# HGRN sample state updates: products over the 32 rows of four sequences, and one masked copy of the values a head

## The chip, the cores and the metric

One Trainium2 chip with 8 cores runs the same program on all of them; core c takes prompt sequence c and 16 of the 128 sample sequences. Times are device microseconds of the slowest core. Within a core, TensorE (PE), VectorE (DVE), ScalarE (ACT) and GpSimd (POOL) run their own instruction streams and meet at semaphores; SyncE (SP) and POOL issue DMAs.

## The reference, cut to what matters

The layer has an mLSTM group and an HGRN2 group of heads. The HGRN2 group has 8 heads with keys and values of 128 each. For the sample half of the batch, each of 128 sequences brings a state and is advanced by 8 tokens, which are one chunk of the recurrence:

```
kd = kc * jnp.exp(b[:, :, -1:] - b)
S_new = jnp.exp(b[:, :, -1])[..., None] * S + jnp.einsum('bhsk,bhsv->bhkv', kd, vc)
```

So for each sequence and head the state, 128 x 128, gets the sum over the sequence's own 8 tokens of key times value, and a decay per key. The new states are an output of the program (`s_S`), as are the outputs of the tokens.

## The kernel before, in words

A core works in two passes: pass 0 over the first 1024 prompt tokens, pass 1 over the other 1024 and the 128 sample tokens (16 sequences of 8). Each pass has three stages, `hgrn`, `mlstm` and `fin` (the output projection), and every stage ends at a barrier of all engines. The change touches the `hgrn` stage of pass 1 alone, which runs from about 590 to 853 us of the span.

In that stage an outer loop runs over the 8 heads h, an inner one over 8 steps s, one for each block of 128 prompt tokens. The order of each engine is written out by hand. At a step TensorE makes scores (L739, L740), sometimes transposes of keys (L718), then "fillers", dense products over the input (L663) that belong to the next head or to the mLSTM group, then the outputs of the block (L754, L758, L762). VectorE at each step updates the prompt's state (L1632), masks the scores (L1621) and then does what the step's branch names. Head 7 has fewer fillers, since there is no next head.

The 128 sample tokens stand on the 128 partitions, 8 in a row for a sequence. The state update of head h for 16 sequences is made in four quarters q4 of 4 sequences. `hs_v` (VectorE, L1669) writes `Vp`, 128 x (4 x 128): the values, repeated for 4 sequences, each copy multiplied by a column of the 0/1 mask `bm16`, so that only the 8 rows of one sequence stay. `hs_update` (TensorE, L782) multiplies the transposed keys of all 128 tokens with `Vp` into one PSUM bank of 512 columns: 4 sequences' sums. `hs_add` (VectorE, L1676) adds the bank to the state tiles `Sst`, and `hs_decay` (POOL, L1904) multiplies by the decay. SP stores the state and loads that of the next head (L2090, L2095); ScalarE casts it for TensorE (L1148), which reads it in `hs_out` at the head's end (L776).

`Vp` has two buffers for the four quarters. Quarters 0 and 1 are masked at step 7 of head h; quarters 2 and 3 only when the product of quarter 0 or 1 has been made, between the adds at step 0 of head h+1. TensorE runs quarters 0 and 1 at step 0 of head h+1, quarters 2 and 3 at step 1. For head 7 all four quarters come after `gate_sums`, one behind the other, followed by three dense products of the mLSTM group (`zo`, L663) and the transposes of the head's outputs (`tr_o`, L726); POOL then makes the last normed outputs (L1897) and the last two decays (L1904), and the barrier follows. PSUM banks are taken from a ring (four banks during the heads, three after them); a product waits until the reader of the bank's last content is done.

## Time and profile before

| what | value |
|---|---|
| median of 3 runs | 1151.72 us (1150.07 to 1188.4) |
| the profiled execution | 1155.72 us; span of its slowest core 1154.1 us |
| spans of its cores | 1137.6 to 1154.1 us |
| PE busy, share of the span | 923.5 us, 80% |
| DVE busy | 651.8 us, 56% |
| POOL busy | 378.9 us, 33% |
| `hgrn` of pass 1 | about 590 to 853 us |
| L1669, the masked values | 32 instructions, 0.68 us median |
| L782, the products | 32 instructions of 512 columns |

The profiled execution is one of several and lies 4.0 us above the median of the timed ones. A matmul's duration in a row contains its way through the array, so the distance between the starts of two is what the engine spends on one; the clock that TensorE was granted has two levels, 1.0 being 2.4 GHz and 0.50 being 1.2 GHz.

### The profile page before, as it was taken

To read this page: it belongs to the slowest core of one execution; us is meant where nothing else is said; L and a number is where in the kernel's file an instruction comes from. 1 tells how busy PE (TensorE), PEld (TensorE's weight loads), DVE (VectorE), ACT (ScalarE), POOL (GpSimd) and SP (SyncE) were. 2 spreads that over 40 slices of the span, in tenths; PEclk is the share of its full clock that TensorE was granted. 3 is DMA by queue.
4 is the path that set the end of the run, shared out by engine and by line. 5 is a ranking of instruction groups with operands and counts; after the bars stand their busy time and mean duration, and the time that the engine had idled before them with its cause. 6 is when DMAs were issued, how large, how long until landed. Compare 5 with 4: busy or idle time off the path is not lost.

```text
span 1154.1 us, 22307 instructions; the slowest of 8 cores (1137.6 to 1154.1 us)
## 1 busy us (share of the span) xinstructions
PE 923.5 (80%) x5354; PEld 502.0 (43%) x5354; DVE 651.8 (56%) x1514; ACT 524.9 (45%) x1062; POOL 378.9 (33%) x456
## 2 busy tenths in 40 slices
PE   3999888887688887879988888987855876876697
PEld 1446444444244443434555545554523544543242
DVE  4333655654266765463367666766344787878234
ACT  3544655554454441445565665565434433332032
POOL 5012332332114455111133344443323365555200
PEclk9898999997889997999999999998776989888887
DMA  9281222222059322632624455433314744322933
GB/s 210 42 173 32 44 37 38 38 37 38 1 73 150 53 43 105 220 115 94 110 43 92 111 112 111 94 70 86 77 44 94 162 125 120 107 86 79 165 115 141
DMA packets 78807, 106.36 MB, mean 92 GB/s; under 512 B 4731, under 2 KB 63739, under 8 KB 78558
## 3 DMA queue, kind: packets, MB, share of 16 engines
q0 software_dynamic: 16960, 39.85, 22.2%
q1 hardware_dynamic: 61726, 65.08, 17.7%
q8 instruction: 53, 0.87, 0.3%
q14 instruction: 68, 0.56, 0.2%
HBM read 117.78 MB, written 26.98 MB: 125 GB/s over the span
## 4 chain that ended last, share of the span: by engine, by line
PE 50%; DVE 17%; issue 14%; ACT 7%; DMA 6%; POOLq 2%; POOL 2%; DVEq 2%; ACTq 0%; SPq 0%
PE bank L663 21%; PE bank L648 6%; PE bank L709 4%; DMA s_wr<-w_seq 3%; PE bank L758 3%; PE bank L695 2%; POOLq L315 2%; DVE s_AC L1575 2%; PE bank L469 1%; PE bank L739 1%; PE bank L740 1%; DVE s_t1t L1460 1%; DVE s_SG L1632 1%; DVE s_xnT L1301 1%; DVE s_w L1443 1%
## 5 line engine op out<-in xcount | busy, mean ns | idle before, releaser
L663 PE MATMUL bank<-s_xnT,s_wr 128*128 128x384 bf16 (+1 forms) x1920 | 418.1, 369 | 42.1 <-DVE s_Cst L1499 13.4
L663 PEld LDWEIGHTS bank<-s_xnT,s_wr 128*128 128x128 bf16 x1920 | 186.2, 103 | 209.0 <-issue 87.5
L1632 DVE SCALAR_TENSOR_TENSOR s_SG<-s_SG,s_Rt,bank 128x128 f32<-128x128 f32 x128 | 44.1, 345 | 152.2 <-PE bank L740 138.1
L1110 ACT ACTIVATE s_Stt<-s_SG,s_Rt 128x128 f32<-128x128 f32 x120 | 47.8, 399 | 164.4 <-DVE s_SG L1632 162.2
L1886 POOL TENSOR_TENSOR s_SQ<-s_Oh 128x384 bf16<-128x384 f32 (+1 forms) x40 | 38.8, 969 | 163.1 <-ACT s_Oh L1122 157.4
L1839 POOL DMA_DIRECT2D s_wr<-w_seq x60 | 35.4, 590 | 119.3 <-PE bank L663 76.1
L1897 POOL TENSOR_TENSOR s_On<-s_Oh,s_ssh 128x384 bf16<-128x384 f32 (+1 forms) x40 | 41.8, 1060 | 97.6 <-ACT s_ssh L1135 65.1
L1244 ACT ACTIVATE s_junk<-s_Y 128x512 bf16<-128x512 f32 x34 | 21.4, 630 | 109.8 <-DVE s_Y L1786 108.7
L758 PE MATMUL bank<-s_Stt,s_QMf 128*128 128x128 f32 x240 | 57.6, 324 | 14.5 <-ACT s_Stt L1110 13.8
L1877 POOL TENSOR_TENSOR s_QMf<-s_QS,s_A 128x512 f32<-128x512 bf16 (+2 forms) x40 | 44.9, 1136 | 67.0 <-ACT s_Rt L1065 48.8
L967 ACT ACTIVATE s_Cd<-s_CF,s_DECb 128x257 bf16<-128x257 f32 x60 | 30.8, 513 | 71.9 <-DVE s_CF L1407 71.4
L1575 DVE TENSOR_TENSOR_SCAN s_AC<-s_msk,s_A 128x384 f32<-128x384 bf16 (+1 forms) x40 | 44.2, 1139 | 31.9 <-ACT s_A L1052 31.5
L1999 POOL TENSOR_TENSOR s_XA<-s_t1t,s_zb 128x768 bf16<-128x768 f32 (+1 forms) x20 | 37.1, 1855 | 72.4 <-DVE s_t1t L1465 54.1
L709 PE MATMUL bank<-s_wr,s_xnT 128*128 128x512 bf16 x272 | 59.0, 379 | 0.0
L695 PE MATMUL bank<-s_XA,s_dg 128*128 128x512 bf16 (+2 forms) x160 | 40.7, 384 | 21.2 <-ACT s_QS L1034 21.2
L758 PEld LDWEIGHTS bank<-s_Stt,s_QMf 128*128 128x128 f32 x240 | 38.9, 204 | 30.0 <-issue 25.1
L1621 DVE TENSOR_TENSOR s_ATsb<-bank,s_cmask 128x128 bf16<-128x128 f32 x128 | 36.3, 284 | 24.9 <-PE bank L740 24.7
L754 PE MATMUL bank<-s_vtok,s_ATsb 128*128 128x128 bf16 x128 | 29.0, 227 | 26.0 <-DVE s_ATsb L1621 25.9
L1407 DVE SCALAR_TENSOR_TENSOR s_CF<-s_CF,s_DECb,bank 128x257 f32<-128x257 f32 x64 | 30.7, 480 | 33.7 <-PE bank L533 32.0
L1786 DVE TENSOR_TENSOR s_Y<-bank,s_Y 128x512 f32<-128x512 f32 x34 | 22.7, 686 | 44.6 <-POOLq L315 21.3
L648 PE MATMUL bank<-s_woA,s_mixB 128*128 128x512 bf16 x136 | 36.1, 418 | 11.0 <-DVE s_Y L1786 10.1
L709 PEld LDWEIGHTS bank<-s_wr,s_xnT 128*128 128x128 bf16 x272 | 26.6, 98 | 32.0
(266 smaller groups left out, 1952.2 us busy)
## 6 DMA issues: line engine op xcount, KB each, us to landing
s_wr<-w_seq POOLq DMA_DIRECT2D x60, 512.0 KB, 6.2
s_Y<-x SPq DMA_DIRECT2D x17, 512.0 KB, 8.4
y<-s_Y SPq DMA_DIRECT2D x17, 512.0 KB, 2.7
s_Sst<-sS SPq DMA_DIRECT2D x16, 512.0 KB, 5.5
sSo<-s_Sst SPq DMA_DIRECT2D x16, 512.0 KB, 3.9
s_Cst<-sC SPq DMA_DIRECT2D x16, 512.0 KB, 4.1
sCo<-s_Cst SPq DMA_DIRECT2D x16, 512.0 KB, 3.3
s_xtO<-x SPq DMA_DIRECT2D x9, 512.0 KB, 4.7
```

The source lines that it names most:

```text
L648: m = e.matmul(banks[b][:, :], lhsT=src_[:, kc % 8, i * 128:(i + 1) * 128], rhs=wo[:, (kc + 8) % 16, :], start=kc == 0, stop=kc == 15)
L663: m = e.matmul(banks[b][:, 0:n], lhsT=wr[:, slot, k, :], rhs=xnT[:, k, c0:c0 + n], start=k == 0, stop=k == 7)
L695: m = e.matmul(banks[b][:, 0:n], lhsT=dg[kc % 2][:, j, :], rhs=XA[:, kc, c0 + j + 1:c0 + j + 1 + n], start=j == 0, stop=j == 3)
L709: m = e.matmul(banks[b][:, :], lhsT=xnT[:, k, i * 128:(i + 1) * 128], rhs=wr[:, s0_:s0_ + 4, k, :], start=k == 0, stop=k == 7)
L758: m = e.matmul(banks[bo][:, oc], lhsT=QMf[h % 2][:, cs], rhs=Stt[i % 2][:], start=False, stop=True)
L1110: e.activation(func=AF.Copy, out=Stt[i % 2][:], in_=SG[:, h, :], scale=Rt[h % 2][:, i:i + 1]).then_inc(*a_tile.up(p, h, i, "St"))
L1575: e.tensor_tensor_scan(out=AC[:, c0:c0 + n], data0=msk64[:, c0:c0 + n], data1=A3[:, c0:c0 + n], initial=0.0, op0=ALU.mult, op1=ALU.add).th ...
L1632: e.scalar_tensor_tensor(out=SG[:, h, :], in0=SG[:, h, :], scalar=Rt[h % 2][:, i:i + 1], in1=banks[ringU.of("u", p, h, i)][:, 0:128], op0= ...
L1877: e.tensor_tensor(out=QMf[h % 2][:, c0:c0 + n], in0=QS[:, c0:c0 + n], in1=A3[:, c0:c0 + n], op=ALU.mult).then_inc(*g_chain.up(p, h, "QMf", u))
L1886: e.tensor_tensor(out=SQ[:, 0:t1 - t0, :], in0=Oh[:, o:o + t1 - t0, :], in1=Oh[:, o:o + t1 - t0, :], op=ALU.mult).then_inc(*g_post.up(p, h ...
L1897: e.tensor_tensor(out=On[u % 2][:, 0:t1 - t0, :], in0=Oh[:, o:o + t1 - t0, :], in1=ssh[:, h % 2, t0:t1].unsqueeze(2).to_broadcast([128, t1 ...
L1999: e.tensor_tensor(out=XA[:, 2 * h:2 * h + 2, c0:c0 + n], in0=t1t[:].rearrange("p c n -> p (c n)")[:, 0:2 * n].rearrange("p (c n) -> p c n" ...
```

## The change

A second mask, `bm4` (128 x 4), is made once at the start from `bm16`: column j is 1 on the rows of the sequences 4 r + j for every r. One `hs_v` a head then writes one `Vp`: on every row the values stand in one of the four copies, that of the row's place within its group of four sequences. Rows 32 q4 to 32 q4 + 31 hold the four sequences of quarter q4, so `hs_update` takes these 32 rows of keys and of `Vp` and contracts over 32 instead of 128. The bank's content is the same as before. `Vp` has one buffer; the second one's place is filled by a larger `spare`, with which nearly all other tiles lie 64 bytes higher (the two masks are rounded up to that).

```diff
-            Vp1 = sb("Vp1", [128, 4, 128], BF16, s3)
-            sb("spare", [128, 128], F32, s3)
+            sb("spare", [128, 378], F32, s3)
-            Vp = [sb("Vp0", [128, 4, 128], BF16, s3), Vp1]
+            Vp = sb("Vp", [128, 4, 128], BF16, s3)
             def hs_update(h, q4):
                 b = hbank(ringD, ("hu", h, q4), v_hs, h, "S", q4)
-                e.wait_ge(*v_hs.at(h, "Vp", q4))
-                e.matmul(banks[b][:, :], lhsT=KMT[h % 2][:, 8, :], rhs=Vp[q4 % 2][:].rearrange("p b v -> p (b v)"), start=True, stop=True
+                e.wait_ge(*v_hs.at(h, "Vp"))
+                rows = slice(32 * q4, 32 * q4 + 32)
+                e.matmul(banks[b][:, :], lhsT=KMT[h % 2][rows, 8, :], rhs=Vp[rows].rearrange("p b v -> p (b v)"), start=True, stop=True
                          ).then_inc(*p_hs.up(h, "u", q4))
...
                 e.wait_ge(*v_const.at("bm16"))
+                e.tensor_reduce(out=bm4f[:], in_=bm16f[:].rearrange("p (r j) -> p j r", j=4), axis=AX.X, op=ALU.add).then_inc(*v_const.up("bm4f"))
+                e.wait_ge(*v_const.at("bm4f"))
+                e.tensor_copy(out=bm4[:], in_=bm4f[:])
...
-            def hs_v(h, q4):
-                if q4 > 1:
-                    e.wait_ge(*p_hs.at(h, "u", q4 - 2))
-                elif h > 0:
-                    e.wait_ge(*p_hs.at(h - 1, "u", q4 + 2))
-                e.tensor_tensor(out=Vp[q4 % 2][:], in0=vtok[:, 8, h * 128:(h + 1) * 128].unsqueeze(1).to_broadcast([128, 4, 128]),
-                                in1=bm16[:, 4 * q4:4 * q4 + 4].unsqueeze(2).to_broadcast([128, 4, 128]), op=ALU.mult).then_inc(*v_hs.up(h, "Vp", q4))
+            def hs_v(h):
+                if h > 0:
+                    e.wait_ge(*p_hs.at(h - 1, "u", 3))
+                e.tensor_tensor(out=Vp[:], in0=vtok[:, 8, h * 128:(h + 1) * 128].unsqueeze(1).to_broadcast([128, 4, 128]),
+                                in1=bm4[:, 0:4].unsqueeze(2).to_broadcast([128, 4, 128]), op=ALU.mult).then_inc(*v_hs.up(h, "Vp"))
...
                             for q4 in (2 * s, 2 * s + 1):
                                 hs_add(h - 1, q4)
-                                if s == 0:
-                                    hs_v(h - 1, q4 + 2)
...
                             if p == 1:
-                                hs_v(h, 0)
-                                hs_v(h, 1)
+                                hs_v(h)
                                 squares(p, h, 1)
...
                     for q4 in range(4):
                         hs_add(7, q4)
-                        if q4 < 2:
-                            hs_v(7, q4 + 2)
```

The order on VectorE from the end of step 7 of head 6 to step 1 of head 7, before (the same instructions stand there for the earlier heads):

```order
L1669 TENSOR_TENSOR s_Vp<-s_vtok,s_bm 128x512 [waits p_hs] x2
L1640 TENSOR_REDUCE s_ssh<-s_SQ 128x3 [waits g_post]
L1632 SCALAR_TENSOR_TENSOR s_SG<-s_SG,s_Rt,bank 128x128 [waits p_tile,a_chain,a_tile,v_tile]
L1621 TENSOR_TENSOR s_ATsb<-bank,s_cmask 128x128 [waits p_tile]
L1676 TENSOR_TENSOR s_Sst<-s_Sst,bank 128x512 [waits a_hs,p_hs]
L1669 TENSOR_TENSOR s_Vp<-s_vtok,s_bm 128x512 [waits p_hs]
L1676 TENSOR_TENSOR s_Sst<-s_Sst,bank 128x512 [waits a_hs,p_hs]
L1669 TENSOR_TENSOR s_Vp<-s_vtok,s_bm 128x512 [waits p_hs]
L1640 TENSOR_REDUCE s_ssh<-s_SQ 128x3 [waits g_post]
L1632 SCALAR_TENSOR_TENSOR s_SG<-s_SG,s_Rt,bank 128x128 [waits p_tile,a_chain,a_tile,g_const]
L1621 TENSOR_TENSOR s_ATsb<-bank,s_cmask 128x128 [waits p_tile]
L1676 TENSOR_TENSOR s_Sst<-s_Sst,bank 128x512 [waits a_hs,p_hs] x2
```

and with the change, where L1672 is the masked values, L1645 the sum of squares, L1637 the prompt's state, L1626 the mask of the scores and L1679 the add:

```order
L1672 TENSOR_TENSOR s_Vp<-s_vtok,s_bm 128x512 [waits p_hs]
L1645 TENSOR_REDUCE s_ssh<-s_SQ 128x3 [waits g_post]
L1637 SCALAR_TENSOR_TENSOR s_SG<-s_SG,s_Rt,bank 128x128 [waits p_tile,a_chain,a_tile,v_tile]
L1626 TENSOR_TENSOR s_ATsb<-bank,s_cmask 128x128 [waits p_tile]
L1679 TENSOR_TENSOR s_Sst<-s_Sst,bank 128x512 [waits a_hs,p_hs] x2
L1645 TENSOR_REDUCE s_ssh<-s_SQ 128x3 [waits g_post]
L1637 SCALAR_TENSOR_TENSOR s_SG<-s_SG,s_Rt,bank 128x128 [waits p_tile,a_chain,a_tile,g_const]
L1626 TENSOR_TENSOR s_ATsb<-bank,s_cmask 128x128 [waits p_tile]
L1679 TENSOR_TENSOR s_Sst<-s_Sst,bank 128x512 [waits a_hs,p_hs] x2
```

One masking is left at step 7, and the two between the adds are gone; the sum of squares follows the second add directly. VectorE at the end of the stage, from the last sum of squares of head 7 on, before:

```order
L1640 TENSOR_REDUCE s_ssh<-s_SQ 128x3 [waits g_post]
L1676 TENSOR_TENSOR s_Sst<-s_Sst,bank 128x512 [waits a_hs,p_hs]
L1669 TENSOR_TENSOR s_Vp<-s_vtok,s_bm 128x512 [waits p_hs]
L1676 TENSOR_TENSOR s_Sst<-s_Sst,bank 128x512 [waits a_hs,p_hs]
L1669 TENSOR_TENSOR s_Vp<-s_vtok,s_bm 128x512 [waits p_hs]
L1676 TENSOR_TENSOR s_Sst<-s_Sst,bank 128x512 [waits a_hs,p_hs] x2
L1646 SCALAR_TENSOR_TENSOR s_mixB<-bank,s_hncol,s_ZS 128x384 [waits p_post,a_chain] x3
```

and with the change:

```order
L1637 SCALAR_TENSOR_TENSOR s_SG<-s_SG,s_Rt,bank 128x128 [waits p_tile,a_chain,a_tile,v_tile]
L1645 TENSOR_REDUCE s_ssh<-s_SQ 128x3 [waits g_post]
L1679 TENSOR_TENSOR s_Sst<-s_Sst,bank 128x512 [waits a_hs,p_hs] x4
L1651 SCALAR_TENSOR_TENSOR s_mixB<-bank,s_hncol,s_ZS 128x384 [waits p_post,a_chain] x3
```

The four adds follow each other. TensorE's order is the same in both kernels.

## Rows read from the trace of the kernel before

**Rows 1.** The page: span, and busy time, share and instructions by engine.

```profile
span 1154.1 us, 22307 instructions; the slowest of 8 cores (1137.6 to 1154.1 us)
...
PE 923.5 (80%) x5354; PEld 502.0 (43%) x5354; DVE 651.8 (56%) x1514; ACT 524.9 (45%) x1062; POOL 378.9 (33%) x456
```

**Rows 2.** Who waited for whom, TensorE, 590 to 862 us: total, times, longest.

```profile
PE bank L782 <- DVE s_Vp L1669: 3.2, 3, 1.3
```

**Rows 3.** Groups of VectorE, 600 to 850 us: busy, mean ns, idle before.

```profile
L1669 DVE TENSOR_TENSOR s_Vp<-s_vtok,s_bm 128x512 bf16<-128x512 bf16 x28 | 21.1, 773 | 0.0
```

**Rows 4.** Timeline, step 0 of head 2: start, us, engine, instruction, idle before.

```profile
631.18 0.37 ACT L1092 ACTIVATE s_xcT<-bank,s_cbcol 128x128 bf16<-128x128 f32 x1
631.66 1.10 PEld L663 LDWEIGHTS bank<-s_xnT,s_wr 128*128 128x128 bf16 x8 [0.33 <-issue]
...
633.32 0.22 PE L762 MATMUL bank<-s_vtok,s_KMT 128*128 128x128 bf16 x1
633.47 0.22 PE L739 MATMUL bank<-s_QM,s_KM 128*64 128x64 bf16 x1
633.62 0.20 PE L740 MATMUL bank<-s_QM,s_KM 128*128 128x64 bf16 x1
633.66 0.33 PE L718 MATMUL bank<-s_identb,s_KM 128*128 128x128 bf16 x3
633.83 0.59 PE L782 MATMUL bank<-s_Vp,s_KMT 128*128 128x512 bf16 x2
634.26 1.46 PE L663 MATMUL bank<-s_xnT,s_wr 128*128 128x384 bf16 x8
```

**Rows 5.** Timeline, steps 0 and 1 of head 7.

```profile
801.36 0.82 POOL L1886 TENSOR_TENSOR s_SQ<-s_Oh 128x384 bf16<-128x384 f32 x1 [6.12 <-ACT s_Oh L1122]
801.62 1.11 DVE L1669 TENSOR_TENSOR s_Vp<-s_vtok,s_bm 128x512 bf16<-128x512 bf16 x1
802.65 0.54 DVE L1640 TENSOR_REDUCE s_ssh<-s_SQ 128x3 f32<-128x384 bf16 x1
802.88 0.38 PE L782 MATMUL bank<-s_Vp,s_KMT 128*128 128x512 bf16 x1 [1.07 <-DVE s_Vp L1669]
803.57 1.27 DVE L1676 TENSOR_TENSOR s_Sst<-s_Sst,bank 128x512 f32<-128x512 f32 x2
803.79 0.22 PE L754 MATMUL bank<-s_vtok,s_ATsb 128*128 128x128 bf16 x1 [0.54 <-DVE s_ATsb L1621]
805.09 4.16 PE L663 MATMUL bank<-s_xnT,s_wr 128*128 128x384 bf16 x16
811.76 0.59 POOL L1839 DMA_DIRECT2D s_wr<-w_seq  x1 [7.28 <-PE bank L663]
```

**Rows 6.** Windows, head 7: busy of PE, PEld, DVE, ACT, POOL; granted clock; DMA.

```profile
805.00:807.00 2.00, 2.00 (x9) 0.97 (x9) 0.55 (x2) 0.40 (x1) 0.00 (x0) 0.50 0.70 217
```

**Rows 7.** The chain of waits in head 7: start, us, what.

```profile
814.36 5.23 DMA sSo<-s_Sst
819.64 4.39 DMA s_Sst<-sS
```

**Rows 8.** Timeline, end of the stage.

```profile
838.49 0.69 DVE L1676 TENSOR_TENSOR s_Sst<-s_Sst,bank 128x512 f32<-128x512 f32 x1 [7.69 <-PE bank L782]
840.29 0.69 DVE L1669 TENSOR_TENSOR s_Vp<-s_vtok,s_bm 128x512 bf16<-128x512 bf16 x1
841.13 0.38 PE L782 MATMUL bank<-s_Vp,s_KMT 128*128 128x512 bf16 x1 [0.82 <-DVE s_Vp L1669]
841.36 5.74 PE L663 MATMUL bank<-s_xnT,s_wr 128*128 128x384 bf16 x24
846.94 0.33 PE L726 MATMUL bank<-s_identb,s_On 128*128 128x128 bf16 x3
847.42 0.83 POOL L1897 TENSOR_TENSOR s_On<-s_Oh,s_ssh 128x384 bf16<-128x384 f32 x1 [12.77 <-PE bank L726]
```

**Rows 9.** Weight loads at the step from products over 4 rows to 128.

```profile
879.33 0.13 PEld L511 LDWEIGHTS bank<-s_wr,s_XA 128*128 128x128 bf16 x2 [0.17 <-issue]
```

More of the change, by code:

```diff
@@ L135, in build_program @@
         bm16 = sb("bm16", [128, 16], BF16)
+        bm4f = sb("bm4f", [128, 4], F32)
+        bm4 = sb("bm4", [128, 4], BF16)
         msk64 = sb("msk64", [128, 1152], BF16)
```

## The prediction, as made before the changed kernel ran

> **What bounds the kernel now.** I read the page first. The span is 1154.1 us, and TensorE is busy for 923.5 of them, VectorE for 651.8 [rows 1]. The profiled execution took 1155.72 us, so 1.6 us lie around the span; it stands 4.0 us above the median of 1151.72. TensorE is the engine to ask first, and a change that mostly relieves VectorE is worth what VectorE makes TensorE wait.
>
> Second, the groups of VectorE: in 600 to 850 us the masked values take 21.1 us in 28 instructions, 773 ns each [rows 3]; with the first four the stage has 32. The change drops 24 of the 32, so some 18 us of VectorE work. Third, the waits of TensorE: over the whole stage it waited for the masked values three times, 3.2 us in all, the longest 1.3 [rows 2]. 29 of the 32 masks were ready before the product came to them. That is the gap between 18 and 3. Fourth, the timeline, to see where the three waits lie: one in head 7 at 802.88, 1.07 us [rows 5], the others at the end of the stage, the last at 841.13, 0.82 us [rows 8]. In heads 1 to 6 TensorE is not held by VectorE around the products: fillers (L663) and outputs follow the products directly [rows 4].
>
> **The change part by part.**
>
> The masks of step 7 (two become one, for each head): nothing. TensorE then is in the fillers and the head's outputs, and the next thing VectorE does for it waits for scores that TensorE has yet to make. The two new instructions for `bm4` at the start run while VectorE waits for the first input tile; nothing, and the most they could cost is their own length, under 1 us for two narrow instructions, since a masking of 512 columns takes 0.69 [rows 8]. The 64 bytes by which tiles move: nothing.
>
> Heads 1 to 6, the masks between the adds: two of some 0.6 and 1.1 us are gone from VectorE. Behind them stand the sum of squares and the next update and mask, and TensorE's scores that release these come from its own chain [rows 4]. I put it at nothing. The cover is the fillers between the products and the next output.
>
> Head 7 has almost no fillers, and there the mask is on the path. Before: the second mask ends at about 802.65, the sum of squares runs to about 803.1, then update and score mask, and TensorE's output starts at 803.79 [rows 5]. With the masks gone both adds end before 801.62, where the second mask began, but the sum of squares must wait for POOL's squares, which end at 801.36 + 0.82 = 802.18 [rows 5]. So it starts at 802.22 rather than 802.65, and everything behind it comes 0.43 us earlier. The removed wait of 1.07 us is thus worth 0.43 only: what is late next is POOL. This shift reaches the end: the fillers at 805.09 follow, POOL's weight load at 811.76 waits for them, behind it the decay, the store of 5.23 us and the load of 4.39 us of the states, which head 7's last outputs need [rows 5, 7]. Sum: -0.43 us.
>
> End of the stage: before, products 3 and 4 wait for their masks, the fourth runs at 841.13, the three dense products start at 841.36, and then the transposes at 846.94 and POOL's last work at 847.42, which waited for TensorE and holds the barrier [rows 8]. After: the first add starts at 838.49 as before and takes 0.69; two adds in a row take 1.27 [rows 5], so one follows the other by 0.60. The fourth product needs the bank of the first add: 838.49 + 0.69 + 0.15 = 839.33, where 0.15 is what lies between the end of the last mask, 840.29 + 0.69 = 840.98, and the product at 841.13 [rows 8]. The first dense product needs the bank of the second add: 839.09 + 0.69 + 0.15 = 839.93. So it starts 841.36 - 839.93 = 1.43 us earlier. Sum: -1.43 us. What holds it next is the second add.
>
> The products over 32 rows. A pair now takes 0.43 of TensorE: from 633.83 to the next start at 634.26 [rows 4], 0.22 for one of 512 columns. No row shows one of this form. The ends: they could run beside each other, since they use other rows of the array and other banks: 0.22 less a pair. Or they gain nothing and the array has to change its shape before and after them. The nearest rows for that are L739, whose 64 columns of output differ from its neighbours': L762 of 128 columns to L739 takes 0.15 where its columns are 0.05, and L739 of 64 columns to L740 takes 0.15 where they are 0.03, against 0.04 from L740 to L718 [rows 4]. So 0.10 in and 0.12 out: 0.22 more a pair. Between -0.22 and +0.22 I take 0. It is nearest to both: the switch is in the rows, and the use of different rows by neighbours is what the form of the product adds. Only heads 1 to 6 count, 12 pairs; in head 7 and at the end TensorE waits for VectorE around them anyway. Of the 12, those of step 0 are followed by a filler whose second half waited for ScalarE's L1092 (631.18 + 0.37, then the weight load at 631.66, where the engine's row shows 0.33 of idle time) [rows 4]: TensorE itself loses 0.13 there, so a gain of such a pair is lost in that wait, and a loss is lessened by 0.13. Bounds: 6 x -0.22 = -1.3 us, and 12 x 0.22 - 6 x 0.13 = +1.9 us; taken 0.
>
> The Trainium skill bears on both ends. "TensorE: Matmul & The Clock Gate", section "Measured speedup vs the span model", has four products over 32 rows each and 512 columns run 3.07 times as fast as one after the other; by it alone the sum would be 1.3 us lower. "TensorEngine Tiling (Array Packing)", section "Key Properties", says that changing the tiling mode drains the engine, which speaks against the change; the distances at L739 agree with it, and by it alone the sum would be 1.9 us higher. No row yet shows either for 32 rows.
>
> Sum: -0.43 - 1.43 + 0 = -1.9 us. Against the profiled execution that is 1153.8 us; against the median, 1149.8 us.
>
> **The rivals.**
>
> A. The forecast, removed waits of 1.9 us and a pair that costs what it did: 1149.8 us, chance 0.45.
>
> B. Pairs overlap at no price for the switch: the mechanism is that 32 rows of the array work while 32 others do; -1.3 more, 1148.5 us. The skill's first page above is its source; against it stand the distances at L739. Chance 0.13.
>
> C. The clock. After the waits of head 7 the granted clock is 0.50 in 805 to 807 us, the lower level of 1.2 GHz [rows 6]: 16 fillers take 4.16 us there, where 8 take 1.46 at full clock [rows 4, 5], thus 16 take 2.76. The dense products at the end take 5.58 us (841.36 to 846.94) [rows 8] where 24 at that pace take 3 x 1.30 = 3.9. If the shorter waits leave the clock up in both places, 1.4 and 1.7 us come on top: 1149.8 - 3.1 = 1146.7 us. Against it: most of the waiting around them stays. Chance 0.14.
>
> D. Slower than before: entering and leaving the 32-row form costs more than at L739 and nothing overlaps. The place is steps 0 and 1 of heads 1 to 6. At a price c for each pair the loss is 12 c - 6 x 0.13; it eats the 1.9 us when c is over 0.22. The next dearer row is the way back from products over 4 rows, where the weight load stood idle for 0.17 us at the lower clock [rows 9]; with as much on the way in, c = 0.33 and the loss is 3.2 us: 1149.8 + 3.2 = 1153.0 us. For it: two drains for each pair are certain if they exist, and each pair is alone. Chance 0.2.
>
> E. Nothing comes out: the waits removed come back elsewhere, as behind POOL's squares or in the exchange of the states, whose store and load together are 9.6 us and vary with the other transfers [rows 7]. 1151.7 us. Chance 0.08.
>
> **How the numbers follow.** The likeliest is A, 1149.8 us. Low end: all gains, 1151.72 - 1.9 - 1.3 - 3.1 = 1145.4, less the 1.65 us by which the lowest run before lies under the median: 1143.8. High end: case D, 1153.0; the profiled execution shows that one can lie 4 us over the median, and I take 3 of them, 1156. Range 1144 to 1156 us. A measurement of this kernel tells 2%, 23 us, from no change. No case above comes near: for 23 us slower a pair would have to cost 2.1 us more, and VectorE's 18 us would all have to be on the path to make it 2% faster, and would still fall short. Within 2%: 0.97; faster 0.015; slower 0.015.
>
> **What would show it right or wrong.** VectorE's masked values are 8 instead of 32 and its busy time falls by some 18 us while the span falls by about 2. The wait of L782's successor for the masked values is gone, and the output after it in head 7 waits for the score mask still, with VectorE waiting for POOL's squares. At the end of the stage the first dense product starts about 1.5 us after the first add. In heads 1 to 6 the distance from the first product of a pair to the filler is 0.43 us; 0.22 would speak for B, over 0.6 for D. A clock of 1.0 just behind the products of head 7 would speak for C. The prediction would be wrong if the period of a head, from one start of the head's first scores to the next, changed by more than 0.3 us, or if the stage's savings of 1.9 us were not in the time at which the barrier falls.

## The result and the profile after

The changed kernel takes 1147.13 us (median of 20 runs) against 1153.33 for the one before (20 runs): ratio 0.996, 95% interval 0.9948 to 0.9973, thus 3.1 to 6.0 us faster. Four of the 20 executions before and one of the 20 after were in the chip's slower state; ratio and interval leave them out, and the medians of the others are 1151.65 and 1147.03 us. Run again without a change it came to 1144.94 us, ratio 0.9932 (0.9904 to 0.9961). The forecast was a gain of 1.9 us: the time is inside the range and within 2%, but the gain was forecast too small.

The page of the changed kernel, then the group of the masked values on VectorE in 600 to 850 us (the page shows core 2, its slowest; all other rows below are of core 4 where they name no other):

```profile
span 1149.7 us, 22263 instructions; the slowest of 8 cores (1128.8 to 1149.7 us)
...
PE 917.4 (80%) x5354; PEld 499.4 (43%) x5354; DVE 640.2 (56%) x1492; ACT 525.3 (46%) x1062; POOL 375.0 (33%) x456
```

```profile
L1672 DVE TENSOR_TENSOR s_Vp<-s_vtok,s_bm 128x512 bf16<-128x512 bf16 x7 | 4.8, 680 | 0.0
```

Against [rows 1, 3] there are 22 fewer instructions on VectorE and one masking a head, 680 ns instead of 773. The same stretch as a window (busy time of PE, PEld, DVE, ACT and POOL, granted clock, DMA share, GB/s), before and after:

```profile
600.00:850.00 250.00, 207.75 (x1402) 127.05 (x1401) 155.89 (x373) 134.60 (x271) 97.57 (x91) 0.92 0.40 89
```

```profile
600.00:850.00 250.00, 203.91 (x1403) 124.46 (x1402) 141.29 (x352) 136.28 (x274) 97.26 (x99) 0.93 0.41 94
```

VectorE loses 14.6 us of busy time in the stage. What TensorE waited for, 590 to 862 us (total, times, longest), before and after:

```profile
PE bank L754 <- DVE s_ATsb L1621: 8.7, 15, 0.9
```

```profile
PE bank L755 <- DVE s_ATsb L1626: 10.7, 16, 1.4
...
PE bank L784 <- DVE s_Sst L1679: 1.0, 1, 1.0
```

The three waits for masked values [rows 2] are gone, 3.2 us in all. In their place one wait for the first add has come, 1.0 us, and the waits for the masked scores grew by 2.0 us, from 8.7 to 10.7. Step 1 of head 2, which answers to the pair of [rows 4] (that pair is of step 1 too; only the first two of those rows are of step 0):

```profile
633.12 0.33 PE L719 MATMUL bank<-s_identb,s_KM 128*128 128x128 bf16 x3
...
633.38 0.39 PE L784 MATMUL bank<-s_Vp,s_KMT 32*128 32x512 bf16 x2
...
633.70 1.47 PE L664 MATMUL bank<-s_xnT,s_wr 128*128 128x384 bf16 x8
```

Two 512-column products together take 0.39 us where one alone takes 0.37 or 0.38: they start at the same time. From them to the filler it is 0.32 us (before 0.43), and from the last transpose to them 0.15 (before 0.06); the changed kernel's 0.32 and 0.15 hold for every pair of heads 1 to 6 on all cores. Head 7, step 1, as [rows 5], and the window behind it, as [rows 6]:

```profile
801.24 0.82 POOL L1884 TENSOR_TENSOR s_SQ<-s_Oh 128x384 bf16<-128x384 f32 x1 [6.12 <-ACT s_Oh L1124]
801.35 0.61 PE L784 MATMUL bank<-s_Vp,s_KMT 32*128 32x512 bf16 x2
...
802.24 0.56 DVE L1645 TENSOR_REDUCE s_ssh<-s_SQ 128x3 f32<-128x384 bf16 x1 [1.25 <-POOL s_SQ L1884]
...
803.39 0.22 PE L755 MATMUL bank<-s_vtok,s_ATsb 128*128 128x128 bf16 x1 [1.43 <-DVE s_ATsb L1626]
```

```profile
804.50:806.50 2.00, 2.00 (x8) 0.97 (x9) 0.55 (x2) 0.40 (x1) 0.00 (x0) 0.50 0.82 227
```

The products no longer wait for masked values, the output behind them waits for 1.43 us instead of 0.54, and the clock still falls to 0.50. This one pair does not start together: its second product starts 0.24 us after the first, on the other cores 0.24 to 0.29, so that the two take 0.61; no run was made for the reason. The end of the stage, as [rows 8]; first the wait of the third product before, which those rows do not show:

```profile
839.93 0.38 PE L782 MATMUL bank<-s_Vp,s_KMT 128*128 128x512 bf16 x1 [1.33 <-DVE s_Vp L1669]
```

```profile
835.59 0.39 PE L784 MATMUL bank<-s_Vp,s_KMT 32*128 32x512 bf16 x3
836.09 2.48 DVE L1679 TENSOR_TENSOR s_Sst<-s_Sst,bank 128x512 f32<-128x512 f32 x4 [6.28 <-PE bank L784]
837.03 0.37 PE L784 MATMUL bank<-s_Vp,s_KMT 32*128 32x512 bf16 x1 [1.04 <-DVE s_Sst L1679]
837.52 4.06 PE L664 MATMUL bank<-s_xnT,s_wr 128*128 128x384 bf16 x24
841.41 0.33 PE L727 MATMUL bank<-s_identb,s_On 128*128 128x128 bf16 x3
841.89 0.83 POOL L1895 TENSOR_TENSOR s_On<-s_Oh,s_ssh 128x384 bf16<-128x384 f32 x1 [8.24 <-PE bank L727]
```

Three products start together, the fourth waits for the first add. The 24 dense matmuls take 3.89 us to the transposes, where they took 5.58 [rows 8]. The clock shows why; windows over the dense products, before and after (0.64 is the mean of a stretch in which the clock went from 1.0 to 0.50):

```profile
841.30:844.10 2.80, 2.80 (x12) 1.43 (x12) 0.97 (x2) 0.00 (x0) 0.00 (x0) 0.64 0.00 0
```

```profile
837.50:839.40 1.90, 1.88 (x12) 1.19 (x13) 1.06 (x2) 0.00 (x0) 0.00 (x0) 1.00 0.00 0
```

### The profile page after: what moved, and what is told of

Its sections match the earlier page's. It is cut to its first block, busy times and chain, and to the rows that moved or that the text cites. A ratio compares the mean times of both kernels' runs of the same rounds, so it can differ in the third digit from the quotient of the medians.

```text
span 1149.7 us, 22263 instructions; the slowest of 8 cores (1128.8 to 1149.7 us)
## 1 busy us (share of the span) xinstructions
PE 917.4 (80%) x5354; PEld 499.4 (43%) x5354; DVE 640.2 (56%) x1492; ACT 525.3 (46%) x1062; POOL 375.0 (33%) x456
## 4 chain that ended last, share of the span: by engine, by line
PE 50%; DVE 16%; issue 13%; ACT 7%; DMA 6%; POOL 2%; POOLq 2%; DVEq 2%; ACTq 0%; SPq 0%
PE bank L664 21%; PE bank L649 5%; PE bank L710 4%; DMA s_wr<-w_seq 3%; PE bank L759 3%; PE bank L696 3%; DVE s_AC L1580 2%; POOLq L316 2%; PE bank L470 1%; PE bank L740 1%; DVE s_t1t L1465 1%; PE bank L741 1%; DVE s_SG L1637 1%; DVE s_w L1448 1%; DVE s_xnT L1306 1%
## 5 line engine op out<-in xcount | busy, mean ns | idle before, releaser
L664 PE MATMUL bank<-s_xnT,s_wr 128*128 128x384 bf16 (+1 forms) x1920 | 423.3, 372 | 42.3 <-DVE s_Cst L1504 13.4
L1637 DVE SCALAR_TENSOR_TENSOR s_SG<-s_SG,s_Rt,bank 128x128 f32<-128x128 f32 x128 | 44.1, 344 | 158.5 <-PE bank L741 140.9
L1895 POOL TENSOR_TENSOR s_On<-s_Oh,s_ssh 128x384 bf16<-128x384 f32 (+1 forms) x40 | 41.3, 1048 | 94.1 <-ACT s_ssh L1137 64.9
L1626 DVE TENSOR_TENSOR s_ATsb<-bank,s_cmask 128x128 bf16<-128x128 f32 x128 | 36.2, 283 | 25.0 <-PE bank L741 24.7
L1645 DVE TENSOR_REDUCE s_ssh<-s_SQ 128x3 f32<-128x384 bf16 (+1 forms) x40 | 24.1, 602 | 33.0 <-POOL s_SQ L1884 32.5
```

What stands on the lines that cost most here:

```text
L664: m = e.matmul(banks[b][:, 0:n], lhsT=wr[:, slot, k, :], rhs=xnT[:, k, c0:c0 + n], start=k == 0, stop=k == 7)
L1637: e.scalar_tensor_tensor(out=SG[:, h, :], in0=SG[:, h, :], scalar=Rt[h % 2][:, i:i + 1], in1=banks[ringU.of("u", p, h, i)][:, 0:128], op0= ...
L1895: e.tensor_tensor(out=On[u % 2][:, 0:t1 - t0, :], in0=Oh[:, o:o + t1 - t0, :], in1=ssh[:, h % 2, t0:t1].unsqueeze(2).to_broadcast([128, t1 ...
```

## Where the time went, by stretches

Each number is the mean over the 8 cores of one profiled execution, from the starts of the instructions named; in the column of the last four products two cores each of the kernel before, e2 and e5 are left out, since the record of one product is missing there. "span" is the mean of the cores' spans over the timed runs. That of the kernel before is over three chips: 1143.8 us on the one of e1 to e4, 1144.1 on that of e5 to e8 and 1144.7 on that of the repeat, e9, e11 and e12.

| kernel | first scores of head 1 to those of head 7 | head 7, step 1 | step 2 | last four products: first to dense | dense to transposes | head 7 to barrier | span | ratio |
|---|---|---|---|---|---|---|---|---|
| before | 202.85 | 3.87 | 4.71 | 3.37 | 4.94 | 53.85 | 1144.1 | |
| changed | 203.52 | 3.65 | 4.98 | 1.92 | 3.90 | 50.39 | 1137.7 | 0.9960 |
| changed, again | 203.64 | 3.67 | 5.13 | 1.92 | 3.90 | 50.95 | 1138.0 | 0.9932 |
| e1 32 rows, four masks | 202.78 | 3.86 | 4.79 | 3.51 | 6.01 | 55.23 | 1145.4 | 1.0019 |
| e2 128 rows, one mask | 203.69 | 3.66 | 5.13 | 1.93 | 3.90 | 50.86 | 1138.2 | 0.9983 |
| e3 end waits back | 203.66 | 3.61 | 4.85 | 3.61 | 6.39 | 54.08 | 1142.7 | 1.0012 |
| e4 pairs split | 207.89 | 3.68 | 4.81 | 1.92 | 3.90 | 50.32 | 1139.5 | 0.9995 |
| e5 before, waits filled | 202.52 | 3.86 | 4.78 | 3.38 | 3.90 | 53.25 | 1141.2 | 0.9979 |
| e6 transposes spread | 203.64 | 3.63 | 5.00 | 1.95 | other order | 47.04 | 1135.9 | 0.9925 |
| e7 squares later | 211.78 | 2.47 | 4.92 | 1.92 | 3.90 | 48.34 | 1144.8 | 1.0024 |
| e8 e6, e7, fourth bank | 211.24 | 2.53 | 5.54 | 1.33 | other order | 44.09 | 1139.8 | 0.9984 |
| e9 e8, head 7 alone | 204.02 | 2.36 | 4.97 | 1.33 | other order | 43.15 | 1128.8 | 0.9866 |
| e11 changed, head 7 filled | 203.49 | 3.60 | 3.31 | 1.92 | 3.90 | 48.66 | 1137.1 | 0.9946 |
| e12 e9, head 7 filled | 203.65 | 2.39 | 3.33 | 1.33 | other order | 40.64 | 1129.6 | 0.9860 |

From the scores of head 1 to the barrier it is 256.70 us before and 253.91 after (254.59 in the repeat): 2.1 to 2.8 us less, made of +0.7 or +0.8 in heads 1 to 6, -0.22 or -0.20 in step 1 of head 7, +0.27 or +0.42 in its step 2, -0.44 or -0.47 in its step 6 (3.37 to 2.93 and 2.90; the reason was not looked for), -0.6 or -0.1 between its step 7 and the four products, a stretch that also takes 14.1 to 16.7 us from core to core in the kernel before, -1.44 at the four products and -1.04 at the dense ones.

Step 2 of head 7 is two cases. On six cores it takes 4.64 to 4.72 us, as before (4.64 to 4.75). On cores 2 and 5, and on three cores in the repeat, it takes 5.84 to 5.87: there the clock is at 0.50 already at the output ahead of it and through all 16 fillers. Core 2:

```profile
807.11 5.29 PE L664 MATMUL bank<-s_xnT,s_wr 128*128 128x384 bf16 x16
```

## The experiments

**e1: the products' form alone.** The kernel before, with products over 32 rows from its four masked copies:

```diff
-  e.matmul(banks[b][:, :], lhsT=KMT[h % 2][:, 8, :], rhs=Vp[q4 % 2][:]...
+  rows = slice(32 * q4, 32 * q4 + 32)
+  e.matmul(banks[b][:, :], lhsT=KMT[h % 2][rows, 8, :], rhs=Vp[q4 % 2][rows]...
```

> The kernel before with one edit: the products contract over the 32 rows of their four sequences, while all four maskings and their waits stay. Theory W (the gain is waits removed, and the clock that stays up behind the shorter wait): a pair of products costs 0.47 us in place of 0.49, 12 pairs are 0.2 us; the end of the stage is unchanged, 3.3 us from the first of the last four products to the first dense one, and the three dense products take 5.6 us on most cores; time as before, ratio 1.000 within 0.002. Rival R (the 32-row form itself brings the gain, by two products beside each other or by its effect on the clock): ratio 0.996, dense products 3.9 us on all cores.

Measured: ratio 1.0019 (1.0002 to 1.0036). The end of its stage:

```profile
839.96 0.39 PE L783 MATMUL bank<-s_Vp,s_KMT 32*128 32x512 bf16 x2
841.89 0.37 PE L783 MATMUL bank<-s_Vp,s_KMT 32*128 32x512 bf16 x1 [1.54 <-DVE s_Vp L1670]
843.09 0.37 PE L783 MATMUL bank<-s_Vp,s_KMT 32*128 32x512 bf16 x1 [0.83 <-DVE s_Vp L1670]
843.39 5.75 PE L663 MATMUL bank<-s_xnT,s_wr 128*128 128x384 bf16 x24
```

The pairs overlap as in the changed kernel, yet the time doesn't fall. The first of the two waits grows from 1.33 to 1.54, since the products before it are over sooner. The clock did no better either: the dense products take 5.59 us on five cores and 6.7 on three. The form of the products brings nothing by itself.

**e2: the single masking alone.** The changed kernel with products over all 128 rows (it leaves out the separation of the four groups, so each bank gets the sum over all of them):

```diff
-  e.matmul(banks[b][:, :], lhsT=KMT[h % 2][rows, 8, :], rhs=Vp[rows]...
+  e.matmul(banks[b][:, :], lhsT=KMT[h % 2][:, 8, :], rhs=Vp[:]...
```

> The changed kernel with the products contracted over all 128 rows; it leaves out the separation of the four groups, so the sample states are sums over the wrong tokens, and only its time is read. Theory W: pairs go back to 0.49 us, the end keeps its gain: 1.9 to 2.1 us from the first of the last four products to the first dense one (the four products now take 0.22 each instead of three at once, but the wait for the adds covers it), dense products 3.9 us on all cores; ratio 0.996. Rival R: gain lost, ratio 1.000.

Measured: 1148.73 us, ratio 0.9983 (0.997 to 0.9996), against the forecast 0.996 and a smaller gain than that of the repeat (0.9904 to 0.9961). By stretches, and in the mean span (1138.2 against 1137.7 and 1138.0), it is the changed kernel, and the conclusion rests on these: the stage's gain is that of the single masking; the 32 rows are what makes a single copy possible. The single masking comes with `bm4` and the moved tiles in every run, so these are not told apart.

**e3: the waits at the end put back.** The changed kernel with two further maskings into a tile nobody reads, between the last adds, and products 3 and 4 waiting for them:

```diff
-  e.wait_ge(*v_hs.at(h, "Vp"))
+  e.wait_ge(*(v_hs.at(7, "X", q4 - 2) if h == 7 and q4 > 1 else v_hs.at(h, "Vp")))
...
                         hs_add(7, q4)
+                        if q4 < 2:
+                            hs_x(q4)
```

> The changed kernel with two maskings put back between the last adds of the stage, into a tile that nothing reads, and products 3 and 4 of head 7 waiting for them. Theory W: first of the last four products to first dense one 3.3 us again (+1.4), and if the wait before them is what lets the clock fall, the three dense products take 5.6 us on most cores again (+1.7): from head 7's first scores to the barrier about 53 to 55 us instead of 50; ratio 0.998 to 0.999. Rival C (the clock behind the products was luck of that execution, or due to the 32-row form): +1.4 us alone, dense products 3.9 us.

Measured: ratio 1.0012 (0.9998 to 1.0025). TensorE at the end:

```profile
831.07 0.37 PE L785 MATMUL bank<-s_Vp,s_KMT 32*128 32x512 bf16 x1 [1.54 <-DVE s_VpX L1680]
832.27 0.58 PE L785 MATMUL bank<-s_Vp,s_KMT 32*128 32x512 bf16 x1 [0.83 <-DVE s_VpX L1680]
832.78 6.85 PE L665 MATMUL bank<-s_xnT,s_wr 128*128 128x384 bf16 x24
839.47 0.33 PE L728 MATMUL bank<-s_identb,s_On 128*128 128x128 bf16 x3
```

Two maskings of 0.68 us cost 1.69 us of waiting and another 2.49 at the dense products (6.39 against 3.90 in the mean), and the whole gain is gone; the time is a little above the forecast 0.998 to 0.999. So the stage's gain is made at this place, and over half of the price of putting the waits back is the clock.

**e4: pairs split.** The changed kernel with the transposes of the keys between the two products of a pair:

```diff
+                        upd = p == 1 and h > 0 and s < 2
+                        if upd:
+                            hs_update(h - 1, 2 * s)
                         if s == 0:
                             tr_k(p, h, 0)
...
-                        if p == 1 and h > 0 and s < 2:
-                            hs_update(h - 1, 2 * s)
-                            hs_update(h - 1, 2 * s + 1)
+                        if upd:
+                            hs_update(h - 1, 2 * s + 1)
```

> The changed kernel with the transposes of the keys put between the two products of a pair, in steps 0 and 1 of heads 1 to 7, so that no product of 32 rows has another beside it. If a pair costs as before only because the overlap (0.22 us saved) pays for the change of form (0.10 in, 0.10 out), then each step now pays two changes each way and has no overlap: 4 x 0.10 + 0.44 instead of 0.2 + 0.22, so +0.42 us a step, +5 us over the 12 steps of heads 1 to 6 less what waits absorb (0.13 a head): about +4 us, ratio 0.999 to 1.000 against the kernel before. If the change of form costs nothing of its own, +0.22 a step, +2 us.

Measured: ratio 0.9995 (0.9978 to 1.0013). Step 1 of head 2:

```profile
627.01 0.38 PE L784 MATMUL bank<-s_Vp,s_KMT 32*128 32x512 bf16 x1
627.33 0.34 PE L719 MATMUL bank<-s_identb,s_KM 128*128 128x128 bf16 x3
627.61 0.39 PE L784 MATMUL bank<-s_Vp,s_KMT 32*128 32x512 bf16 x1
627.92 0.34 PE L664 MATMUL bank<-s_xnT,s_wr 128*128 128x384 bf16 x1
```

A product by itself takes 0.32 or 0.31 to its successor instead of 0.22, and what stands ahead of it some 0.10 more. Steps 0 and 1 each grow by 0.42 us in each of the six heads, twelve pairs 5.1 us; the stretch as a whole grows by 4.3 (203.6 to 207.89). The change of form is a real cost, and the pair just pays for it with its overlap.

**e5: the same waits, filled.** The kernel before, with 5 and 3 products of 512 columns into an unused bank in the two waits at the end:

```diff
+  if q4 == 2:
+      e.wait_ge(*a_tile.at(1, 7, "Oh", 2))
+  for _ in range((0, 0, 5, 3)[q4]):
+      e.matmul(banks[5][:, :], lhsT=KMT[1][:, 8, :], rhs=xnT[:, 0, 0:512], start=True, stop=True)
   hs_update(7, q4)
```

> The kernel before with eight extra products of 512 columns into a bank that nobody reads, in the two waits of TensorE between the last four products (five and three of them); nothing else is changed, the waits for the masks stay as long as they are. Theory C (the clock falls because TensorE idles there, whatever the products' form): the three dense products behind take 3.9 us on all cores in place of 5.6 on most, while 3.3 to 3.4 us still lie between the first of the last four products and the first dense one; about -1.0 to -1.7 us, ratio 0.999. Rival (the dense products are slow for a reason of their own, or the 32-row form keeps the clock up): they take 5.6 on most cores, ratio 1.000 or above.

Measured: ratio 0.9979 (0.9961 to 0.9998). TensorE at the end, and the clock over the dense products:

```profile
834.79 1.24 PE L836 MATMUL bank<-s_xnT,s_KMT 128*128 128x512 bf16 x5
836.29 0.38 PE L782 MATMUL bank<-s_Vp,s_KMT 128*128 128x512 bf16 x1 [0.25 <-DVE s_Vp L1673]
836.50 0.81 PE L836 MATMUL bank<-s_xnT,s_KMT 128*128 128x512 bf16 x3
837.49 0.38 PE L782 MATMUL bank<-s_Vp,s_KMT 128*128 128x512 bf16 x1 [0.18 <-DVE s_Vp L1673]
837.72 4.06 PE L663 MATMUL bank<-s_xnT,s_wr 128*128 128x384 bf16 x24
```

```profile
837.70:841.60 3.90, 3.90 (x25) 2.36 (x25) 0.93 (x2) 0.00 (x0) 0.00 (x0) 1.00 0.00 0
```

The masked values come as late as ever (3.37 us to the dense products), and these take 3.90 on all 8 cores. So it was not the lateness of the products but TensorE's standing idle before them that cost the second part; useless products buy it back. Idle time of 1.33 and 0.82 us does not always cost it: in the kernel before cores 2, 6 and 7 have the same two waits and 3.90 us, and what differs there is not known.

**e6: what is late next at the end.** The changed kernel with one transpose group of head 7's output ahead of each dense product instead of all three behind:

```diff
-                for c, w in ((0, "z"), (0, "o"), (1, "z")):
+                for n_, (c, w) in enumerate(((0, "z"), (0, "o"), (1, "z"))):
+                    if p == 1:
+                        tr_o(p, 7, n_)
                     zo(p, 0, c, w)
-                for u in range(nu):
-                    tr_o(p, 7, u)
+                if p == 0:
+                    for u in range(nu):
+                        tr_o(p, 7, u)
```

> The changed kernel with the three transposes of head 7's outputs put ahead of the three dense products, one before each, in pass 1. The barrier at the stage's end waits for POOL's last normed output and two decays, which wait for the first of these transposes: in the changed kernel 1.9 + 3.9 + 6.9 = 12.7 us from the last products to the barrier. Theory: POOL starts 4 us earlier, and the barrier comes at about 8.5 us, so -4 us, ratio 0.992 to 0.993. Rival: the barrier then waits for TensorE's dense products or the waits between them let the clock fall, and less than 2 us come.

Measured: ratio 0.9925 (0.9898 to 0.9953); head 7 to barrier 47.04 against 50.39 and 50.95, so 3.3 to 3.9 us; in the time of the whole kernel it can't be told from the repeat's 0.9932. POOL's last normed outputs had waited behind the dense products, as the 8.24 us ahead of L1895 show.

**e7: what is late next in head 7.** The sum of squares moved from step 0 to step 1, and POOL's decay ahead of its weight load, in every head of the pass:

```diff
-                            if h > 0:
-                                squares(p, h - 1, nu - 1)
+                        if s == p and h > 0:
+                            squares(p, h - 1, nu - 1)
...
+                        if p == 1 and h > 0 and s in (1, 2):
+                            hs_decay(h - 1, s - 1)
                         if s == 2:
                             load_w(p, 10 + 2 * h)
...
-                        if p == 1 and h > 0 and s in (1, 2):
-                            hs_decay(h - 1, s - 1)
```

> The changed kernel with VectorE's last sum of squares of a head moved from step 0 to step 1 of the next one (pass 1), behind the update and the score mask, and POOL's decay of the second half of the states put ahead of the weight load that waits for TensorE. Theory: in head 7 the sum of squares no longer holds the mask behind POOL's squares (step 1 of head 7 takes 2.6 to 3.2 us instead of 3.6), and the states of head 7 are exchanged some 7 us earlier, so the wait ahead of the head's last outputs goes (last scores to those outputs 2.5 to 3.5 us instead of 4.5): -1.5 to -3 us, ratio 0.994. Rival: step 1 keeps its time since ScalarE and the products set it, and the exchange was hidden: no change against the changed kernel, ratio 0.996.

Measured: ratio 1.0024 (1.0002 to 1.0046), a miss. Head 7 to barrier did fall, by 2.0 to 2.6 us, but heads 1 to 6 rose by 8.2. POOL, VectorE and TensorE in steps 2 and 3 of head 2, and last L1557 in the changed kernel:

```profile
640.91 1.90 POOL L1902 TENSOR_TENSOR s_Sst<-s_Sst,s_P 128x1024 f32<-128x1024 f32 x1 [1.21 <-DVE s_Sst L1679]
```

```profile
641.15 2.21 DVE L1557 TENSOR_TENSOR s_dg<-s_identb,s_cwcol 128x512 bf16<-128x512 bf16 x1
```

```profile
647.90 0.22 PE L755 MATMUL bank<-s_vtok,s_ATsb 128*128 128x128 bf16 x1 [1.25 <-DVE s_ATsb L1626]
```

```profile
635.26 0.68 DVE L1557 TENSOR_TENSOR s_dg<-s_identb,s_cwcol 128x512 bf16<-128x512 bf16 x1
```

L1557 took 0.68 us in the changed kernel. Here POOL's decay has started 0.24 us ahead of it; L1557 takes 2.21 us and ends 0.55 us after the decay does, as if it had been held until POOL was done. Everything behind it on VectorE is late, and TensorE waits for the masked scores (step 2 of this head grows from 3.27 to 4.10 us, step 3 from 3.05 to 3.93). The two moves were not run one without the other, so the share of each is open.

**e8: all three, and a fourth bank.** e6 and e7, and four banks for the last four products (`ringD.use([0, 1, 2, 5])`), so that the fourth needn't wait for the first add.

> The changed kernel with the edits of the two kernels before it together, and the fourth of the last products put into a fourth bank, so that all four run at once and the dense products wait for the first add alone. Theory: the effects add, -4 -2 -0.6 us on the changed kernel, ratio 0.990. Rival: the barrier is then set by POOL's two decays, which wait for the adds, and the fourth bank brings nothing: ratio 0.992.

Measured: ratio 0.9984 (0.9966 to 1.0001). The end is as wanted (1.33 us to the dense products, 44.09 to the barrier), but e7's loss in heads 1 to 6 takes 7.7 us of it, and the forecast 0.990 was missed.

**e9: the same for head 7 alone.** e8, with the two moves of e7 only where h is 7 (the tail order and the fourth bank stay):

```diff
-                        if s == p and h > 0:
+                        if h > 0 and s == (1 if p == 1 and h == 7 else 0):
                             squares(p, h - 1, nu - 1)
...
+                        if p == 1 and h == 7 and s == 2:
+                            hs_decay(h - 1, s - 1)
                         if s == 2:
                             load_w(p, 10 + 2 * h)
...
-                        if p == 1 and h > 0 and s in (1, 2):
+                        if p == 1 and h > 0 and s in (1, 2) and (h < 7 or s == 1):
                             hs_decay(h - 1, s - 1)
```

> The changed kernel with the tail order and the fourth bank, and the moved sum of squares and decay for head 7 alone; heads 1 to 6 keep their order. If the 8 us that heads 1 to 7 lost came from these moves inside heads 1 to 6, the time from head 1 to head 7 is 203.5 us again, and from head 7's first scores to the barrier 44 us remain: -6 us on the changed kernel, ratio 0.990. If they came from elsewhere, they stay lost.

Measured: 1137.99 us, ratio 0.9866 (0.9833 to 0.9899): faster than both kernels, and by more than the forecast 0.990. TensorE at its end:

```profile
833.79 0.39 PE L784 MATMUL bank<-s_Vp,s_KMT 32*128 32x512 bf16 x4
834.11 0.34 PE L727 MATMUL bank<-s_identb,s_On 128*128 128x128 bf16 x3
835.11 1.46 PE L664 MATMUL bank<-s_xnT,s_wr 128*128 128x384 bf16 x8 [0.66 <-DVE s_Sst L1683]
```

All four products run together, 0.39 us; before, 3.37 us lay between the first of them and the dense products, here 1.32.

**e10: the changed kernel again**, unaltered.

> The changed kernel once more, unchanged, on the chip and in the minutes of the others. If its ratio is a property of the kernel: 0.996 within 0.0015, the dense products 3.9 us on all cores, pairs 0.47, head 7's first scores to the barrier 49.6 to 51.8. If the final stage's time of 80.3 against 84.1 us (mean of cores) was the kernel's doing, it stays at 80; if it was that execution's, it may come out anywhere from 77 to 84.

Measured: 1144.94 us, ratio 0.9932 (0.9904 to 0.9961), outside the expected 0.996 within 0.0015; all 8 cores have 3.90 us at the dense products once more.

**e11: the waits of head 7 filled.** The changed kernel with 8 and 20 products of 128 columns in the waits of its steps 0 and 1:

```diff
+                        for _ in range((8, 20)[s] if p == 1 and h == 7 and s < 2 else 0):
+                            e.matmul(banks[5][:, 384:512], lhsT=identb[:], rhs=identb[:], start=True, stop=True)
                         output(p, h, s)
```

> The changed kernel with 8 and 20 extra products of 128 columns into columns that nobody reads, in TensorE's waits of steps 0 and 1 of head 7. Theory C: the clock falls behind these waits too because TensorE idles there; with them filled step 2 of head 7 takes 3.3 us instead of 4.7, and the barrier comes about 1.4 us earlier: ratio 0.995. Rival: the clock falls anyway, or the extra products hold the outputs up: step 2 stays at 4.7, step 1 gets longer, ratio 0.996 or 0.997.

Measured: ratio 0.9946 (0.9922 to 0.9969). Head 7:

```profile
803.94 1.29 PE L825 MATMUL bank<-s_identb 128*128 128x128 bf16 x20
805.39 0.22 PE L755 MATMUL bank<-s_vtok,s_ATsb 128*128 128x128 bf16 x1 [0.16 <-DVE s_ATsb L1628]
...
806.67 2.76 PE L664 MATMUL bank<-s_xnT,s_wr 128*128 128x384 bf16 x16
```

The 16 fillers take 2.76 us instead of 4.14 and the step 3.31 instead of 4.98 or 5.13; the stage is 1.7 to 2.3 us shorter. In the time of the whole kernel that can't be told from the changed one's two results.

**e12: e9 with head 7 filled**, 8 and 8 such products.

> The kernel of the first of these four with 8 and 8 extra products of 128 columns in the waits of steps 0 and 1 of head 7. Theory C: another -1 to -1.4 us, ratio 0.989. Rival: no change against that kernel.

Measured: 1137.74 us, ratio 0.986 (0.9827 to 0.9893). The stage is 2.5 us shorter than e9's at the barrier (40.64 against 43.15), the time the same within its uncertainty.

## Why the prediction came out too small

**The steps that held.** VectorE's 24 maskings as such gained nothing; most of what the stage gained came at its end, where waits were removed. At the end of the stage, from the first product, the dense product was forecast at 839.93 - 838.00 = 1.93 us and measured at 837.52 - 835.59 = 1.93; it waits for the second add, the fourth product for the first. In head 7 POOL's squares are late next, as said. The sum for the pairs held: -0.02 us a pair (0.15 + 0.32 = 0.47 against 0.06 + 0.43 = 0.49).

**Pairs: right sum, by a road that was not the one taken.** I chose 0 between an overlap that gains 0.22 and a switch that costs 0.22, as if one of the two would hold or each by half. In heads 1 to 6 both held in full: starts 0.00 apart, and 0.10 more on either side, close to the 0.10 and 0.12 at L739 [rows 4]. The sign I named, 0.22 or over 0.6 from product to filler, looked at one side only; it read 0.32. Rival D failed on its premise that nothing overlaps; e4 shows its price (0.42 a pair) where the products stand apart. Its dearer price does not come out of [rows 9] either: 0.17 us of idle time also stands between the weight loads of like products at the lower clock (L663 at 862.03, 862.35 and on in the kernel before), so the row shows no price of a way back. Rival B failed on the free switch. Both pages of the Trainium skill that were weighed bear on this. "TensorE: Matmul & The Clock Gate", section "Measured speedup vs the span model", has four products over 32 rows and 512 columns 3.07 times as fast as one after the other. In e9 four take 0.32 us to the next matmul, 2.75 times less than 4 x 0.22, with the way back in it. "TensorEngine Tiling (Array Packing)", section "Key Properties", says that a change of tiling mode drains the engine. The trace agrees as far as 0.10 us is lost on each side.

**Head 7, -0.43: mis-sized.** Measured -0.22 in the mean, -0.29 on core 4 (3.85 to 3.56). I let the sum of squares start 0.04 us after POOL's squares; it starts 0.18 after them (801.24 + 0.82 = 802.06 to 802.24). That alone leaves 0.29. But the gain did not reach the end as I had it: step 2 gave it back, +0.27 in the mean and +0.42 in the repeat, since on two of the 8 cores, three in the repeat, the fillers ran at the lower clock from their first to their last, and the step took 5.85 us instead of 4.7. Steps 1 and 2 together are +0.05 us, in the repeat +0.22. The clock was a term here too, against the change, and rival C had weighed it only as a gain.

**The end of the stage, -1.43: right for the wait, and short of the clock.** This is the step that failed most: the dense products were moved, not shortened. They fell from 5.56 to 5.58 us to 3.90 on five cores (three had 3.90 before), -1.04 in the mean and -1.67 where it came; how many cores had been at the lower clock before is that one execution's. It was the second half of rival C, to which I gave 0.14 and tied both places together. Its argument against, "most of the waiting around them stays", was not worked out: of 1.33 + 0.82 = 2.15 us of waiting at the end 1.04 stays, while in head 7 the 1.43 us that replaces 1.07 + 0.54 left the clock at 0.50. e3 and e5 show it from both sides: the waits back, 6.39; the waits as before but filled, 3.90.

**Heads 1 to 6, 0: wrong by +0.7 to +0.8 us.** That is 0.12 us a head, but single heads moved by more than the 0.3 us that I had set as the mark of failure, and by this mark the prediction failed. In the mean of the cores the period of head 2 changed by +0.47, head 3 by -0.36, head 5 by +0.92 (34.09 to 35.01) and head 6 by -0.66; in the repeat by +0.87, -0.62, +0.66 and -0.42. The sum is small only because they partly cancel. e1 and e2 put it to the masks, or the moved tiles that come with the single one, not to the products' form: 202.78 with four, 203.69 with one. Over the 8 cores the changed kernel and e2 differ from the one before at the same steps: head 2 step 4 +0.36 and +0.35, head 5 step 6 +0.77 and +0.76, head 6 step 3 +0.36 and +0.35, head 6 step 5 -1.14 in both. Two things are seen there. One is the clock's return after the same wait: windows of 2 us at step 6 of head 5, before and after:

```profile
755.90:757.90 2.00, 2.00 (x13) 1.15 (x12) 1.21 (x4) 0.72 (x3) 0.00 (x0) 0.79 0.00 0
```

```profile
755.80:757.80 2.00, 2.00 (x10) 1.05 (x9) 1.21 (x4) 0.72 (x3) 0.00 (x0) 0.50 0.00 0
757.80:759.80 2.00, 2.00 (x8) 0.92 (x7) 1.83 (x4) 2.00 (x5) 1.74 (x2) 0.52 0.00 0
```

The other is VectorE, which once stands 0.35 us longer between two of its own instructions, at step 4 of head 2 (the kernel before has no such row in this stage on this core):

```profile
644.22 0.17 DVE L1592 COPY s_Fh<-s_AC 128x8 f32<-128x8 f32 x1
644.84 0.69 DVE L1594 TENSOR_TENSOR s_AC<-s_AC,s_Et 128x512 f32<-128x512 f32 x1 [0.46 <-DVE s_Fh L1592]
```

Why either falls where it does is open; no run was made for it.

**VectorE's busy time, -18 us: read from the wrong row.** The busy time of the masked values alone fell by 18.7 us (24.1 to 5.4 over the whole span), that of all VectorE in the stage by 14.6, the page's by 11.6. Busy time counts an overlap once, and neighbours on VectorE overlap: L1640 starts 0.08 us before the 1.11 us of the mask are over [rows 5]. The two pages also show different cores, 4 and 2.

**What stays open.** The barrier falls 2.1 to 2.8 us earlier, near the 1.9 of the sum, but by luck: the clock's gain at the end and the losses in heads 1 to 6 and in step 2 of head 7 partly cancel. The time fell by 4.6 us, 7.8 in the repeat, the mean span by 6.1 to 6.4. Behind the barrier the one profile of before takes 296.6 us, e1's 295.2, all others 286.3 to 292.9, though the code there is the same; e5, which has the kernel before's masks and tiles, takes 292.2, no more than the changed kernel. Whether the kernel before is really slower there, or its one profile was, is not settled. e4 and e9 show how much lies outside the stage: in e4 the barrier falls 1.5 us later than before and the mean span is still 4.3 us shorter on the same chip, and in e9 the barrier falls 9.5 us earlier and the mean span is 15.9 us shorter. The forecast's rule, that the savings are in the time at which the barrier falls, thus covers a third to a half of the fall of the mean span.

## What to carry to other kernels

A removed wait is worth its length less what is late next, plus or minus what the clock does to the work behind it; work out the second part for each place by itself, from how much idle time stays there, and look whether useless products in the wait would do the same. A lighter VectorE was worth nothing here where TensorE didn't wait for it (heads 1 to 6 became 0.7 us longer), and a reordering that helps a thin last head can cost over three times as much in the full ones: make it for the last head alone (e9 against e7). Products over different rows of the array should stand beside each other, so that one change of form serves several.

## What the runs showed of the hardware

- Products of 32 rows and 512 columns on different rows and banks start together: two in 0.39 us, three in 0.39, four in 0.39, one in 0.37 to 0.39. The pair in step 1 of head 7 is the exception, its starts are 0.24 to 0.29 us apart. Going to this form costs 0.10 us (0.15 in place of 0.06) and coming back 0.10 (0.32 in place of 0.22) at full clock.
- Waits of 1.33 and 0.82 us with a product between them were followed by the lower clock, 0.50, for a part of the 24 matmuls behind them on five of eight cores, and by 1.0 on the other three; with 1.54 and 0.83 on all 8 (e1, e3) the lower clock came, with 1.04 alone on none. With products without use in these waits (e5), or in those of head 7 (e11), it was 1.0 behind them on all 8.
- A masking of 512 bf16 columns on VectorE takes 0.68 us by itself, 1.11 when POOL's squares had started 0.26 us ahead of it [rows 5], and L1557, of the same size, 2.21 beside POOL's decay of 1.90 us (e7): it ends some 0.55 us after POOL in both of the latter cases.
